# A projection tile's 24 matmuls in two halves of twelve, in place of four quarters of six, between the steps of a chunked recurrence

### What does this kernel compute?

```python
h = rmsnorm(x, norm1_w[l])
proj = h @ w_in[l]                       # (2048, 1024) @ (1024, 3840)
q, f_logit, i, g = jnp.split(proj[..., :HG_COLS], 4, axis=-1)
o_hg = hgrn2_mixer(q, f_logit, i, g, ...)            # gated linear recurrence, chunks of 64
o_rw = rwkv7_mixer(proj[..., HG_COLS:], ...)         # S_t = S(diag(w) - kk (a*kk)^T) + v k^T
x = x + jnp.concatenate([o_hg, o_rw], axis=-1) @ w_out[l]
h = rmsnorm(x, norm2_w[l])
x = x + (silu(h @ ffn_w1[l]) * (h @ ffn_w3[l])) @ ffn_w2[l]
return rmsnorm(x, final_norm_w)
```

### Which lines change?

Of the names of a step, each tile had four (`k0` to `k3`), at each of which TensorE issued a quarter of the tile. Now it issues nothing for the even ones, and half of the tile at `1` and at `3`: the first half where the second quarter stood, the second where the fourth stood. The `dwda` tile keeps its quarters, and the other engines' programs are unchanged.

```diff
@@ project_slot on TensorE
-                if name[0] in "kvfi" and name != "first":
-                    product(b, name[0], p, int(name[1]), 4)
+                if name[0] in "kvfi" and name[1] in "13":
+                    product(b, name[0], p, int(name[1]) // 2, 2)
```

### What does the profiler show before the change?

How to read it: one execution, slowest core, us unless ns; L and a number is a source line. 1 busy time by engine, 2 the same in 40 slices (tenths; PEclk the granted TensorE clock), 3 DMA queues, 4 the chain that set the end, 5 groups by cost and what they waited for, 6 DMA issues and landing times. The chain is left out here.

```text
span 1295.0 us, 28126 instructions; the slowest of 8 cores (1282.0 to 1295.0 us)
## 1 busy us (share of the span) xinstructions
PE 1186.5 (92%) x11704; PEld 947.0 (73%) x11704; DVE 811.6 (63%) x1103; ACT 600.1 (46%) x1022; POOL 342.1 (26%) x370
## 2 busy tenths in 40 slices
PE   1999698999999999999999999998979978999997
PEld 1676466777777777777777777788878867788885
DVE  4676675768577676858867685565635645555443
ACT  3466545454555545455554555434323324444342
POOL 6223222434332233433234342321312320000000
PEclk9899899999999999999999999899978988999999
DMA  5455444324235332423323242343243119455530
GB/s 123 137 140 147 129 138 125 107 76 129 67 99 167 96 107 63 137 73 99 115 82 107 85 121 66 115 131 103 67 131 93 37 34 325 165 179 179 191 130 33
DMA packets 209358, 150.49 MB, mean 116 GB/s; under 512 B 12112, under 2 KB 200016, under 8 KB 209232
## 3 DMA queue, kind: packets, MB, share of 16 engines
q1 hardware_dynamic: 209232, 148.68, 38.3%
HBM read 120.22 MB, written 28.44 MB: 115 GB/s over the span
## 5 line engine op out<-in xcount | busy, mean ns | idle before, releaser
L73 PE MATMUL r_bank<-rows_hi,r_w_hi 128*128 128x512 f32 (+2 forms) x648 | 274.3, 423 | 19.7 <-DVE rows_lo L68 10.6
L75 PE MATMUL r_bank<-rows_hi,r_w_lo 128*128 128x512 f32 (+2 forms) x648 | 246.1, 380 | 0.0
L74 PE MATMUL r_bank<-rows_lo,r_w_hi 128*128 128x512 f32 (+2 forms) x648 | 245.8, 379 | 0.0
L73 PEld LDWEIGHTS r_bank<-rows_hi,r_w_hi 128*128 128x128 f32 x648 | 123.5, 191 | 76.4 <-issue 43.3
L68 DVE TENSOR_TENSOR r_w_lo<-rows_raw,r_w_hi 128x1024 fp32r<-128x1024 f32 x81 | 108.8, 1344 | 82.6 <-ACT r_w_hi L63 82.3
L75 PEld LDWEIGHTS r_bank<-rows_hi,r_w_lo 128*128 128x128 f32 x648 | 123.7, 191 | 24.2
L1624 POOL TENSOR_TENSOR r_bl<-r_at,lm 128x512 f32<-128x512 f32 x80 | 118.4, 1480 | 84.3 <-PE r_bank L623 79.0
L74 PEld LDWEIGHTS r_bank<-rows_lo,r_w_hi 128*128 128x128 f32 x648 | 124.2, 192 | 20.0 <-issue 4.5
L623 PEld LDWEIGHTS r_bank<-r_ts,r_bl 64*64 64x64 f32 x2560 | 85.5, 135 | 45.6 <-issue 32.9
L623 PE MATMUL r_bank<-r_ts,r_bl 64*64 64x64 f32 x2560 | 99.8, 223 | 18.3 <-DVE r_ts L1254 12.0
L945 ACT ACTIVATE r_ys<-r_bank 128x256 f32<-128x256 f32 x160 | 59.6, 383 | 116.1 <-PE r_bank L623 112.8
(11 more groups left out here) (254 smaller groups left out, 2322.3 us busy)
## 6 DMA issues: line engine op xcount, KB each, us to landing
rows_raw<-in_w_in_dram SPq DMA_DIRECT2D x81, 512.0 KB, 5.2
f_up_raw<-in_ffn_w_dram SPq DMA_DIRECT2D x22, 1024.0 KB, 7.5
channels<-in_x_t_dram SPq DMA_DIRECT2D x16, 512.0 KB, 8.5
s_rw<-r_out_bk SPq DMA_DIRECT2D x16, 512.0 KB, 3.8
r_bk_ch<-s_rw SPq DMA_DIRECT2D x16, 512.0 KB, 5.0
r_hg_ch<-s_hg SPq DMA_DIRECT2D x16, 512.0 KB, 5.9
rows_raw<-in_ffn_w_dram SPq DMA_DIRECT2D x6, 1024.0 KB, 10.1
f_dn_raw<-in_ffn_w_dram SPq DMA_DIRECT2D x5, 1024.0 KB, 10.7
```

What stands on the lines that cost most here:

```text
L73: eng.matmul(out, lhs[0], rhs[0], start=first, stop=False)
L74: eng.matmul(out, lhs[0], rhs[1], start=False, stop=False)
L75: return eng.matmul(out, lhs[1], rhs[0], start=False, stop=last)
```

### How fast was the old version?

| | |
|---|---|
| time, median of 3 | 1298.22 us (1296.31 to 1327.6) |
| span of the profiled execution, slowest core | 1295.0 us (cores 1282.0 to 1295.0) |
| TensorE busy | 1186.5 us, 92% |
| VectorE, ScalarE, GpSimd busy | 811.6, 600.1, 342.1 us |
| TensorE busy in 440 to 580 us (projection and mix together) | 137.41 of 140 us, granted clock 1.00 |
| VectorE, ScalarE busy in 440 to 580 us | 92.00, 70.20 us |

### Did it help?

Slower: a run takes 2.4% more time than it did.

| | before | changed |
|---|---|---|
| time, median | 1297.26 us (1293.51 to 1327.6, 4 runs) | 1329.73 us (1322.7 to 1358.15, 4 runs) |
| ratio to before, 95% interval | | 1.0241 (1.0202 to 1.0280) |
| span of the profiled slowest core | 1295.0 us | 1327.0 us |
| TensorE busy on it | 1186.5 us, 92% | 1190.0 us, 90% |
| granted clock, median core of each die | 0.974, 0.975 | 0.963, 0.963 |

The account below looks back on a forecast made before the run. TensorE was taken as the limit in the 12 steps where projection and mix run together. About 25 us gained and 33 to 39 lost made a net loss of some 8 us: 1305 us predicted, 1286 to 1322.

Parts of the forecast that it names:

- Loss one: Ahead of y2, without the quarter v0, TensorE waits about 1.5 us for VectorE's transpose: nine steps, 14 us lost.
- Loss two: y8 to z8, y16 to z16, y32 to z32 with nothing between: z waits for ScalarE; nine steps, 16 us lost.
- Loss three: In three unit 0 steps, y4 to z4 and z16 to y32 stand bare: 3 us each, 9 us lost.
- Gain one: Fewer changes between projection and mix: eight fewer runs a step, up to 1.6 us; 14 to 19 us in 12 steps.
- Gain two: y16 and y32, waiting for VectorE, get twelve matmuls ahead in most steps: 6 to 10 of 12.0 us gained.

### Why was the prediction wrong?

The prediction was 1305 us (1286 to 1322), a loss of 8 us; the kernel took 1329.7, a loss of 31 to 32. The direction was right; the size failed. Two gains, some 25 us together, were counted of which the time kept little, and one cost, the lower clock, was put at nothing; it was about 13 us. That the forecast was not further off is luck: one of its losses, 16 us, was hardly there, and its three losses add up to 39 us, of which the sum took 33. With its own 39 it would have been 14 us of loss; without the loss that was not there, none.

The names below: in the mix, which TensorE runs between the pieces of projection, a product `y` is copied out by ScalarE for the product `z`, whose result VectorE subtracts and transposes for the next `y` (`y2 z2` to `y32 z32`). A projection step is one of 16, in blocks of units 0 to 3; its tiles are `k`, `v`, `f` and `i`, and unit 0 has one more.

**The main cause.** The quarter of v that stood ahead of `y2` covered a latency that does not depend on TensorE: from the product ahead of it to `y2` 5.3 us pass in both kernels, for ScalarE's copies, VectorE's masks and its transpose. Without that quarter TensorE stands idle there for 1.62 us, 13.0 us in eight steps, and the clock falls behind some of these waits. With the v tile alone put back in quarters the ratio to the kernel before fell from 1.0241 to 1.0124; with v alone in halves it was 1.0162. The other part is the unit 0 steps, where the extra names of a step shift all tiles by some places: with them alone put back the ratio was 1.0130. So by the times each bears about half. In the mean of the cores, over the steps beside the mix, v bears 15 to 20 of 27.1 us and unit 0 7 to 11, by which of the two is put back first. With v and unit 0 put back, and k, f and i of units 1 to 3 still in halves, the kernel is level with the one before (ratio 1.0009, 0.9983 to 1.0035).

**Loss one, the wait of y2: right.** Predicted 1.5 us in nine steps, 14 us; measured 1.62 us in eight of them for the transpose and 0.83 us in the ninth for GpSimd, 13.8 us.

**Loss two, the bare pairs y8 to z8, y16 to z16 and y32 to z32 in units 1 to 3: wrong.** 16 us were predicted, for the wait of each `z` for ScalarE's copy with no projection work ahead of it. There is hardly any such wait: 0.83 us at `z16` in two of the nine steps, on every core, and with f and i alone in halves the steps from unit 1 to 2 and 2 to 3 take 54.1 us, as before. Where there is none, the changed kernel's `z` products start 1.21, 1.43 and 1.21 us after the start of their `y` products, which in these places last 1.37 to 1.38 us: `y` itself is stretched (1.15 us elsewhere). By the times of the rows its second half waits for VectorE's second subtraction, and that hides the copy; no run tested this.

**Loss three, unit 0: right in size, 9 us, but in part at other places.** Put back, unit 0 gives 7 to 11 us in the mean of the cores. The prediction named `y4` to `z4` and `z16` to `y32`. `y32` does wait, 2.24 us in place of 0.66, since twelve matmuls behind `y16` end the f tile 1.35 us later and VectorE, before the subtraction for `y32`, works on that tile. At `z4` TensorE does not wait: another product of the step stands between it and `y4`. What the prediction did not name is `y2` of unit 0, which waits 2.36 us for GpSimd in place of 0.98, because a quarter of k stood ahead of it; with only v, or only f and i, in halves it stays at 0.98. So the size was in part luck. The Trainium skill, in "TensorE: Matmul & The Clock Gate" under "Architectural detail: the array is 16× 32×32, not 1× 128×128", says that VectorE takes its queue strictly in order; the trace agrees: with f and i alone in halves the subtraction's input was there by 438.92 us, and it starts at 440.60, behind that work.

**Gain one, fewer breaks between projection and mix: counted in the wrong place.** 14 to 19 us were predicted. A run of twelve does save 0.21 us against two of six, but a step's busy time fell by only 0.88 us, about 11 us in twelve steps. And most breaks were saved where the other engines set the pace: from the norm sum to `y16` 12.4 us and on to `y32` 6.4 us, in both kernels. There they became idle time: with only k, f and i of units 1 to 3 in halves a step is 0.4 us less busy, 0.6 us more idle, and no shorter. With v alone in halves a step is 1.2 us longer for a wait of 1.62, so v's own two breaks may have been kept; no run tested them apart.

**Gain two, twelve matmuls ahead of y16 and y32: nothing.** 6 to 10 us were predicted. The wait of `y16` went from 0.32 to 0.48 us, that of `y32` from 0.75 to 0.80: what was moved ahead of them came from the same stretch, whose length the other engines fix, so the cover did not grow.

**Left out: the granted clock.** The prediction took TensorE at full clock. Behind the new waits it fell to its lower level, 1.2 instead of 2.4 GHz, in some steps: matmuls 0.43 us apart instead of 0.23, a step of 55.5 us at 57.1. With thrown-away matmuls in place of the idle time ahead of `y2`, all these steps ran at 1.00, and those of 57.1 us took 55.5: idle time, not the longer runs, lowers the clock there. The Trainium skill describes this in "TensorE: Matmul & The Clock Gate", under "HAM oscillation — how this bites in real kernels": pauses between bursts put the clock back, and the price is paid each time. The traces agree on the price, 57.07 against 55.51 us; the pauses of its example, waits for DMA of about 3 to 5 us, are longer than the 1.62 us here, and here the measurement decides. Not every such wait did it, and what decides that stays open.

**The sum as measured**, over the steps beside the mix, mean of the cores: idle time 25.1 us more (44.0 less 18.9), the lower clock about 13 us more (16.7 less 4.0), saved breaks about 11 us less by what remains; together 27.1. Of the 3.6 us outside that stretch (of 30.7), 1.3 lie in the step before it, with the first unit 0 `y2`; the rest was not looked into.

### What carries over to other kernels?

Work that is dealt out between the links of a dependent chain is cover for latencies, and each place has its own: before moving some, measure from the producer to the consumer how long the other engines take, and keep that much work there. A saved break or a moved quarter counts only in a stretch that TensorE itself limits; where a chain's length is the same to 0.02 us in both orders, it turns into idle time. Look at every variant of the step, since in the rarer one the same names stand at other places.

### What of the hardware was not expected

An idle time as short as 1.62 us, in a step with 3.45 us of idle time in all, can be followed by a drop to the lower clock (in 20 of 48 such steps of the eight cores): the mean granted clock of the step is then 0.97 and it takes 1.56 us more, about as much as the wait itself. Filling the wait with useless matmuls cost these steps no time, left none of the 48 below 1.00, and won back 3.8 us over six of them, though the kernel's time did not show it beyond its spread.
